# The last quarter of the second MLP matrix by Strassen's seven products, two layers on one core

### What is the reference?

```python
for l in range(DEPTH):
    u = rms_norm(x, norm1_w[l])
    ...                                   # three branches, gates
    x = x + mixed @ w_o[l]
    h = rms_norm(x, norm2_w[l])
    x = x + jnp.square(jax.nn.relu(h @ w_up[l])) @ w_down[l]   # w_up 1024x4096, w_down 4096x1024
```

### Which lines change?

The last quarter becomes Strassen's scheme as well: 14 units dn42 to dn55 in place of db0 to db3 and da0 to da3, with its sums of blocks on VectorE. In the last quarter the product with index 3 is added straight into two blocks of x (not into a sum of products), and the folds of the other product sums come later in VectorE's list. UT4 to UT7 now stand between dn53 and dn54. The order of the words in the lists of ScalarE and VectorE is new throughout the MLP; the order of the stores at the end follows the new order of the blocks.

```diff
-TOKEN_KINDS = ("kva", "sq", "gv", "gr", "wa", "wb", "db", "da")
+TOKEN_KINDS = ("kva", "sq", "gv", "gr", "wa", "wb")
...
-       + ([f"dn{14 * q + i}" for i in range(PRODUCTS * PAIRS)] if q < QUARTERS - 1 else
-          [f"{half}{i}" for half in ("db", "da") for i in range(4)])]
+       + [f"dn{14 * q + i}" for i in range(PRODUCTS * PAIRS)]]
...
-dn30 dn31 dn32 dn33 dn34 dn35 dn36 dn37 dn38 dn39 dn40 dn41 up24 up25 up26 up27 up28 up29 up30 up31 db0 db1 db2 db3
-da0.01 UT4 UT5 UT6 UT7 da0.23 da1 da2 da3""".split()
+dn30 dn31 dn32 dn33 dn34 dn35 dn36 dn37 dn38 dn39 dn40 dn41 up24 up25 up26 up27 up28 up29 up30 up31 dn42 dn43 dn44
+dn45 dn46 dn47 dn48 dn49 dn50 dn51 dn52 dn53 UT4 UT5 UT6 UT7 dn54 dn55""".split()
...
-hl25 fo6 fo7 +up30 hl26 +up31 hl27 +db0 hl28 +db1 hl29 +db2 hl30 +db3 hl31 +da0 +da1 +da2 ry0 ry1 ry2 ry3 +da3 UT4 UT5
-UT6 UT7 +gq0 +gq1 +gk0 rz0 rz1 rz2 rz3""".split()
+hl23 tc5 rs36 +dn40 rs37 +dn41 rs38 +up24 +up25 rs39 +up26 fo7 ta6 rs41 +up27 rs40 +up28 fo6 hl24 +up29 +up30 hl25 ta7
+df3 +up31 hl26 hl27 dl3 su12 +dn42 hl28 sl12 tb6 su13 +dn43 sl13 tb7 +dn44 su14 hl29 hl30 sl14 su15 +dn45 hl31 sl15
+rs42 rs43 +dn46 fo1 +dn47 rs44 rs45 +dn48 td6 +dn49 td7 rs46 +dn50 +dn51 rs47 rs49 +dn52 +dn53 tc6 rs48 fo3 fo4 fo2
+rs50 rs51 tc7 +dn54 fo0 +dn55 UT4 +gq0 rs52 UT5 UT6 rs53 UT7 +gq1 fo5 rs54 rs55 +gk0""".split()
...
-X_TILES = [(_t, _half) for _half in (1, 0) for _t in range(TT)]
+X_TILES = [(0, 1), (2, 1), (1, 1), (3, 1), (0, 0), (1, 0), (2, 0), (3, 0)]
...
                 def down_sums(q, place, t):
 
-                    i = PRODUCT[place]
+                    i, last = PRODUCT[place], q == QUARTERS - 1
                     a, free = tile_ready(dve, l, f"p{PRODUCTS * q + place}", t)
                     if i in (1, 5, 6):
                         row, half = {1: (0, 0), 5: (0, 1), 6: (1, 0)}[i]
                         scaled_into_x(row, t, half, a[:]).then_inc(free, 1)
+                        if last and i != 5:
+                            V.drain().then_inc(x_upd, 1)
+                        return
+                    if last and i == 3:
+                        scaled_into_x(0, t, 1, a[:])
+                        scaled_into_x(1, t, 1, a[:]).then_inc(free, 1)
+                        V.drain().then_inc(x_upd, 2)
                         return
```

More of the change, by code:

```diff
@@ L86 @@
 dn15 dn16 dn17 dn18 dn19 dn20 dn21 dn22 dn23 dn24 dn25 dn26 dn27 up16 up17 up18 up19 up20 up21 up22 up23 dn28 dn29
-dn30 dn31 dn32 dn33 dn34 dn35 dn36 dn37 dn38 dn39 dn40 dn41 up24 up25 up26 up27 up28 up29 up30 up31 db0 db1 db2 db3
-da0.01 UT4 UT5 UT6 UT7 da0.23 da1 da2 da3""".split()
-ACT_LATE = """+wa3 +wb0 +wb1 +wb2 +wb3 V0 V1 V2 V3 +up0 +up1 +up2 sq0 sq1 +up3 sq2 V4 V5 V6 V7 sq3 +up4 rl0 hh0 +up5 rl1 +up6 rl2
-hh1 rl3 hh2 hh3 +up7 dh0 +dn0 rl4 hh4 sh0 rl5 +dn1 hh5 sh1 +dn2 rl6 hh6 rl7 +dn3 sh2 +dn4 sh3 +dn5 hh7 +dn6 +dn7 +dn8
@@ L93 @@
[L93 to L109, removed]
@@ L110 @@
-hl25 fo6 fo7 +up30 hl26 +up31 hl27 +db0 hl28 +db1 hl29 +db2 hl30 +db3 hl31 +da0 +da1 +da2 ry0 ry1 ry2 ry3 +da3 UT4 UT5
-UT6 UT7 +gq0 +gq1 +gk0 rz0 rz1 rz2 rz3""".split()
+dn30 dn31 dn32 dn33 dn34 dn35 dn36 dn37 dn38 dn39 dn40 dn41 up24 up25 up26 up27 up28 up29 up30 up31 dn42 dn43 dn44
+dn45 dn46 dn47 dn48 dn49 dn50 dn51 dn52 dn53 UT4 UT5 UT6 UT7 dn54 dn55""".split()
+ACT_LATE = """+wa3 +wb0 +wb1 V0 +wb2 +wb3 V1 V2 V3 +up0 +up1 sq0 +up2 V4 V5 sq1 V6 +up3 V7 sq2 sq3 +up4 rl0 rl1 hh0 +up5 +up6 rl2
@@ new lines @@
+hh1 hh2 rl3 +up7 dh0 rl4 +dn0 hh3 sh0 hh4 rl5 +dn1 hh5 rl6 sh1 +dn2 hh6 rl7 +dn3 sh2 sh3 +dn4 +dn5 hh7 +dn6 +dn7 +dn8
++dn9 +dn10 +dn11 +dn12 +dn13 +up8 +up9 +up10 +up11 rl8 hh8 +up12 rl9 rl10 hh9 +up13 hh10 +up14 rl11 +up15 hh11 dh1
+rl12 +dn14 hh12 sh4 +dn15 rl13 hh13 rl14 sh5 +dn16 sh6 rl15 +dn17 +dn18 sh7 hh14 +dn19 +dn20 hh15 +dn21 +dn22 +dn23
++dn24 +dn25 +dn26 +dn27 +up16 +up17 +up18 +up19 rl16 +up20 hh16 rl17 rl18 hh17 hh18 +up21 +up22 +up23 rl19 hh19 dh2
+rl20 +dn28 sh8 hh20 +dn29 rl21 sh9 rl22 hh21 +dn30 hh22 rl23 +dn31 +dn32 sh10 +dn33 sh11 +dn34 +dn35 +dn36 +dn37 +dn38
@@ new lines @@
++dn39 hh23 +dn40 +dn41 +up24 +up25 +up26 rl24 +up27 hh24 rl25 hh25 +up28 +up29 +up30 rl26 rl27 hh26 +up31 hh27 dh3
+rl28 +dn42 hh28 sh12 rl29 +dn43 hh29 sh13 +dn44 rl30 hh30 sh14 rl31 +dn45 hh31 sh15 +dn46 +dn47 +dn48 +dn49 +dn50
++dn51 +dn52 +dn53 +dn54 +dn55 +gq0 UT4 +gq1 UT5 UT6 +gk0 UT7""".split()
+DVE_LATE = """+wa3 ra0 +wb0 ra1 +wb1 ra2 ra3 V0 +wb2 +wb3 V1 +up0 V2 +up1 V3 rb0 ta0 rb1 rb2 +up2 rb3 +up3 V4 V5 V6 V7 +up4 RM hl0
++up5 +up6 ta1 df0 +up7 hl1 hl2 dl0 su0 +dn0 tb0 hl3 hl4 su1 +dn1 hl5 tb1 su2 +dn2 sl0 sl1 su3 hl6 +dn3 sl2 rs0 +dn4
@@ new lines @@
+rs1 sl3 +dn5 +dn6 rs2 td0 +dn7 rs3 +dn8 td1 rs5 rs4 +dn9 rs6 rs7 hl7 +dn10 tc0 +dn11 rs8 +dn12 tc1 rs9 +dn13 rs10 +up8
++up9 +up10 +up11 rs11 rs13 hl8 ta2 rs12 +up12 +up13 ta3 hl9 df1 hl10 +up14 +up15 dl1 su4 +dn14 hl11 tb2 +dn15 sl4 hl12
+tb3 su5 hl13 su6 +dn16 sl5 sl6 su7 +dn17 +dn18 td2 rs15 rs14 +dn19 sl7 td3 +dn20 rs16 rs17 hl14 rs18 +dn21 rs19 +dn22
+hl15 +dn23 +dn24 rs21 rs20 tc2 rs22 +dn25 tc3 +dn26 rs23 +dn27 +up16 rs24 rs25 rs27 +up17 ta4 rs26 +up18 +up19 ta5
+hl16 +up20 hl17 hl18 +up21 +up22 df2 +up23 hl19 dl2 su8 sl8 +dn28 tb4 su9 +dn29 tb5 su10 sl9 hl20 hl21 hl22 +dn30 su11
@@ new lines @@
++dn31 sl10 +dn32 rs29 +dn33 rs28 td4 sl11 rs30 +dn34 +dn35 rs31 rs33 rs32 td5 +dn36 +dn37 +dn38 rs35 rs34 tc4 +dn39
+hl23 tc5 rs36 +dn40 rs37 +dn41 rs38 +up24 +up25 rs39 +up26 fo7 ta6 rs41 +up27 rs40 +up28 fo6 hl24 +up29 +up30 hl25 ta7
+df3 +up31 hl26 hl27 dl3 su12 +dn42 hl28 sl12 tb6 su13 +dn43 sl13 tb7 +dn44 su14 hl29 hl30 sl14 su15 +dn45 hl31 sl15
+rs42 rs43 +dn46 fo1 +dn47 rs44 rs45 +dn48 td6 +dn49 td7 rs46 +dn50 +dn51 rs47 rs49 +dn52 +dn53 tc6 rs48 fo3 fo4 fo2
+rs50 rs51 tc7 +dn54 fo0 +dn55 UT4 +gq0 rs52 UT5 UT6 rs53 UT7 +gq1 fo5 rs54 rs55 +gk0""".split()
@@ L266, in hybrid_trunk @@
         h11 = [at("hidden_11_hi", 56, [BK, 2 * P], f32r), at("hidden_11_lo", 58, [BK, 2 * P], f32r)]
-        hq = [at("hidden_last_hi", 56, [KT, SEQ], f32r), at("hidden_last_lo", 48, [KT, SEQ], f32r)]
         h2 = [at("hidden_12_22_hi", 60, [BK, SEQ], f32r), at("hidden_12_22_lo", 52, [BK, SEQ], f32r)]
@@ L384, in raw_view @@
                 return down_block(i // 2, i % 2)
-            if kind in ("da", "db"):
-                return down[i % 2][:, :, i // 2, SEQ * (kind == "db"):SEQ * (kind == "db") + SEQ]
             slot = SLAB[u] % 2
@@ L574, in product @@
                 i, key = PRODUCT[place], f"p{PRODUCTS * q + place}"
-                n, m = l * QUARTERS + q, l * (QUARTERS - 1) + q
+                n = l * QUARTERS + q
                 h, lo = wh_rows[unit_at(l, u) % SPLIT], wl_rows[unit_at(l, u) % SPLIT]
@@ L578, in product @@
                     pe.wait_ge(lo_done, unit_at(l, u) + 1)
-                    ready, first = ((hid_ready, 8 * n), (hid_ready, 8 * n + 4), (sums_ready, 4 * m), (sums_ready, 4 * m),
-                                    (diff_ready, 4 * m), (sums_ready, 4 * m), (hid_ready, 8 * n + 4))[i]
+                    ready, first = ((hid_ready, 8 * n), (hid_ready, 8 * n + 4), (sums_ready, 4 * n), (sums_ready, 4 * n),
+                                    (diff_ready, 4 * n), (sums_ready, 4 * n), (hid_ready, 8 * n + 4))[i]
                     pe.wait_ge(ready, first + 2 * pair + 2)
@@ L787, in _ @@
                         product(l, word, pieces)
-                    elif kind in ("db", "da"):
-                        token_unit(l, word, hq[0], hq[1], pieces, hid_ready, lambda k: 8 * ((l + 1) * QUARTERS - 1) + k + 1)
                     elif l < DEPTH - 1:
@@ L816, in split_high @@
                         act.wait_ge({2: b11_summed, 3: b22_summed, 4: b12_summed, 6: b21_summed}[i],
-                                    2 * (l * (QUARTERS - 1) + q) + pair + 1)
-                elif u[0] == "d":
-                    act.wait_ge(down_full[step_of(u)[1] % 2], (l + 1) * QUARTERS * 32)
+                                    2 * (l * QUARTERS + q) + pair + 1)
                 else:
@@ L1015, in _ @@
                     elif kind == "hh":
-                        if q == QUARTERS - 1:
-                            nc.scalar.activation(hq[0][:, k, :], hid[:, k, :], ACT.Copy).then_inc(hid_hi, 1)
-                        elif k < BK:
+                        if k < BK:
                             nc.scalar.activation(h11[0][:, k, :], hid[:, k, 0:2 * P], ACT.Copy).then_inc(hid_hi, 1)
@@ L1022, in _ @@
                     elif kind == "dh":
-                        act.wait_ge(diff_val, l * (QUARTERS - 1) + i + 1)
+                        act.wait_ge(diff_val, l * QUARTERS + i + 1)
                         nc.scalar.activation(hd[0][:], hd_sum[:], ACT.Copy).then_inc(diff_hi, 1)
                     elif kind == "sh":
-                        act.wait_ge(sums_val, l * (QUARTERS - 1) * BK + i + 1)
+                        act.wait_ge(sums_val, l * QUARTERS * BK + i + 1)
                         nc.scalar.activation(hs[0][:, i % BK], hs_sum[:, i % BK], ACT.Copy).then_inc(sums_hi, 1)
@@ L1475, in _ @@
```

(4 more changed lines are left out.)

### What did one profiled run look like?

One profiled execution on the slowest core, in us unless ns is written; L12 is line 12 of the kernel. 1 busy time (PEld: TensorE's weight loads), 2 busy tenths in 40 slices (PEclk: granted clock), 3 DMA queues, 4 the chain that ended last, 5 costly groups with the idle time before them and its releaser, 6 DMA issues.

```text
span 1587.5 us, 21133 instructions
## 1 busy us (share of the span) xinstructions
PE 1575.3 (99%) x7576; PEld 1293.4 (81%) x7576; DVE 1011.7 (64%) x1431; ACT 724.0 (46%) x1109; POOL 0.2 (0%) x4
## 2 busy tenths in 40 slices
PE   8999999999999999999999999999999999999999
PEld 7877778888888888888887777788888888888887
DVE  5577774554456868696356776655455587787952
ACT  5557552323337363645345566432233464636350
POOL 0000000000000000000000000000000000000000
PEclk9999999999999999999999999999999999999999
DMA  6321222333351322323022212133323514141401
GB/s 225 112 81 54 84 76 80 106 107 102 108 188 54 124 89 106 107 86 131 9 72 98 89 54 81 53 107 106 106 80 106 186 54 163 50 159 54 156 4 53
DMA packets 109319, 153.22 MB, mean 97 GB/s; under 512 B 5120, under 2 KB 81440, under 8 KB 109216
## 3 DMA queue, kind: packets, MB, share of 16 engines
q1 hardware_dynamic: 108496, 151.27, 28.7%
q10 hardware_dynamic: 720, 0.61, 0.1%
HBM read 149.77 MB, written 2.10 MB: 96 GB/s over the span
## 4 chain that ended last, share of the span: by engine, by line
PE 95%; DVE 2%; ACT 1%; DMA 1%; issue 0%; SPq 0%; DVEq 0%; ACTq 0%
PE acc L541 19%; PE acc L543 19%; PE acc L542 19%; PE acc L563 6%; PE acc L565 6%; PE acc L564 6%; PE acc L592 5%; PE acc L594 5%; PE acc L593 5%; PE bank L729 1%; PE bank L748 1%; PE bank L740 1%; DMA raw<-in_w_in_dram 1%; PE bank L609 1%; DVE wl_rows L1051 1%; PE bank L701 0%
## 5 line engine op out<-in xcount | busy, mean ns | idle before, releaser
L541 PE MATMUL acc<-uh,wh 128*128 128x512 f32 x1152 | 452.8, 393 | 4.1 <-DVEq L1145 4.0
L543 PE MATMUL acc<-uh,wl 128*128 128x512 f32 x1152 | 449.1, 390 | 0.0
L542 PE MATMUL acc<-ul,wh 128*128 128x512 f32 x1152 | 449.1, 390 | 0.0
L541 PEld LDWEIGHTS acc<-uh,wh 128*128 128x128 f32 x1152 | 216.6, 188 | 53.7 <-issue 5.4
L827 ACT ACTIVATE wh<-raw 128x1024 fp32r<-128x1024 f32 x142 | 150.5, 1060 | 230.8 <-PE acc L543 151.3
L543 PEld LDWEIGHTS acc<-uh,wl 128*128 128x128 f32 x1152 | 216.6, 188 | 45.7
L542 PEld LDWEIGHTS acc<-ul,wh 128*128 128x128 f32 x1152 | 216.8, 188 | 44.1
L1051 DVE TENSOR_TENSOR wl<-raw,wh 128x1024 fp32r<-128x1024 f32 x142 | 174.0, 1225 | 82.4 <-ACT wh L827 71.4
L827 ACT ACTIVATE wh_rows<-raw_down 128x1024 fp32r<-128x1024 f32 x100 | 106.2, 1062 | 134.4 <-PE acc L594 35.2
L1051 DVE TENSOR_TENSOR wl_rows<-raw_down,wh_rows 128x1024 fp32r<-128x1024 f32 x100 | 122.5, 1225 | 59.3 <-ACT wh_rows L827 51.6
L1081 DVE TENSOR_TENSOR gate_tanh<-acc,rsqrt_rows 128x512 f32<-128x512 f32 x48 | 33.2, 691 | 116.2 <-PE acc L543 116.0
(11 more groups left out here) (235 smaller groups left out, 2449.1 us busy)
## 6 DMA issues: line engine op xcount, KB each, us to landing
raw<-in_w_in_dram SPq DMA_DIRECT2D x39, 1024.0 KB, 5.2
raw<-in_w_up_dram SPq DMA_DIRECT2D x32, 1024.0 KB, 5.7
raw_down<-in_w_down_dram SPq DMA_DIRECT2D x32, 1024.0 KB, 8.6
raw_branch<-in_w_in_dram SPq DMA_DIRECT2D x12, 1024.0 KB, 5.0
raw_branch<-in_w_branch_dram SPq DMA_DIRECT2D x12, 1024.0 KB, 5.0
raw_branch<-in_w_o_dram SPq DMA_DIRECT2D x8, 1024.0 KB, 5.0
x_tokens<-in_x_dram SPq DMA_DIRECT2D x8, 256.0 KB, 8.1
raw_kv<-in_w_in_dram SPq DMA_DIRECT2D x4, 512.0 KB, 4.8
```

What stands on the lines that cost most here:

```text
L541: nc.tensor.matmul(a[:], wh[slot][:, k, :], right_h, start=at_k == 0, stop=False)
L542: nc.tensor.matmul(a[:], wh[slot][:, k, :], right_l, start=False, stop=False)
L543: last = nc.tensor.matmul(a[:], wl[slot][:, k, :], right_h, start=False, stop=at_k == n - 1)
```

### How fast was the old version?

| | |
|---|---|
| profiled execution, span | 1587.5 us |
| median of the timed runs | 1588.47 us |
| TensorE (PE) busy | 1575.3 us, 99% |
| VectorE (DVE) busy | 1011.7 us, 64% |
| ScalarE (ACT) busy | 724.0 us, 46% |
| chain that ended last | PE 95%, DVE 2%, ACT 1%, DMA 1% |
| DMA engines | 28.7% of the span on the main queue |

### What happened to the run time?

The edit hardly moved the run time (+0.47%).

The changed kernel takes 1595.9 us against 1588.56 us beside it: ratio 1.0047, 95% interval 1.0033 to 1.0061. It is slower by 7.3 us, where a gain of 7.9 us was forecast. In the profiled executions the span went from 1587.5 to 1594.0 us. On its page TensorE is busy for 1568.7 us, 6.6 less, but it now does nothing for 25.3 us (1594.0 - 1568.7) in place of 12.2. VectorE went from 1011.7 to 1077.5 us of work, 33 us more per layer, as estimated.

The account below looks back on a forecast made before the run. TensorE was taken to bound the kernel where the change acts: 1588.5 - 10.9 (matmuls saved) + 3 (waiting for late splits and at the layer boundary) = 1580.6 us, range 1577.4 to 1584.5.

Parts of the forecast that it names:

- The saving: Last quarter's products on TensorE: 24 fewer matmuls in each of two layers, 48 x 0.2266 = 10.9 us off the path.
- The amount of work added to VectorE: VectorE, per layer: more splits, sums of weight blocks, hidden-block work and updates, some 34 us in all.
- About 74 of 81.7 remain afterwards: it still fits: VectorE in the last quarter: about 74 us of work in 81.7 us after the change, nearly full but fitting.
- The third quarter as proof that a nearly full VectorE does no harm: Third quarter's products: VectorE works 34.35 of 37.90 us and does not yet make TensorE wait.
- that term of the sum: Waiting added to TensorE's path: 1 us per layer for late splits and 1 us at the layer boundary, 3 us.
- The tail "stays": End of the kernel: unchanged, one update of 0.75 us after the last matmul, then the stores.
- The way to the other side: VectorE 6 us behind its splits in each layer, all products wait: 12 us of waiting, 1589.6 us; slower 0.03.

### Why was the prediction wrong?

**The main cause.** The kernel became slower because in each layer VectorE gets, at the end of the last quarter, more work than fits beside TensorE's. In the second layer, from the end of the eighth of 14 units on, TensorE has six units left, 16.3 us of matmuls, and VectorE has 25.6 us to go (23.13 us of instructions, the rest small gaps), 1.9 of them left over from the units before. What cannot overlap there, and shorter waits at the boundary between the layers, lengthened TensorE's path by 8.4 us in the first layer and 9.0 in the second, and 17.4 us outweigh 10.9 us of saved matmuls. With six folds (the additions of product sums to each other and to x) left out, about 8.7 us of VectorE per layer, the kernel took 1580.56 us, 15.3 less than the changed kernel and 8.0 less than the kernel before.

**The saving: right.** Twenty-four matmuls fewer per layer at 0.2266 us were said to take 10.9 us from the path. In the changed kernel the first 96 matmuls of the last quarter's products take 21.7 us, which is that rate. With the six folds left out 8.0 us of gain show, and waits remain (1.7 us of them behind VectorE's splits and reads of accumulators).

**The amount of work added to VectorE: right.** Some 34 us per layer were forecast, 33 were measured (1077.5 - 1011.7 in two layers). For the last quarter 74 us were forecast, and 73.8 measured (31.95 + 41.85).

**"About 74 of 81.7 remain afterwards: it still fits": wrong, and this is the step that failed.** The forecast weighed VectorE's work against the whole last quarter, up units and products together, and charged 1 us per layer for late splits. But work can't be moved freely in that stretch. Among the up units of the second layer's last quarter, between 1505 and 1523 us, VectorE still idled 7.5 us (2.35 and 3.77 for weights, 1.39 for hidden values), and at the end it had 25.6 us against 16.3. The runs show how far apart the two are: leaving out four early sums of weight blocks (4.9 us per layer) gave 3.2 us in all, 1.6 per layer, and VectorE idled instead; leaving out two late ones (2.45 us per layer, 2.6 with the gaps) gave 5.0 us in all, nearly all of it.

**The third quarter as proof that a nearly full VectorE does no harm: wrong.** There it works for 34.35 of 37.90 us and TensorE doesn't wait. But the third quarter isn't finished when its products are: the last reads of its accumulators and all folds stand in the next quarter's up units, where VectorE has room (27.62 of 43.60 us are work). The last quarter has no such successor. Its folds, reads and updates have to be over before x is complete, that is before the next layer's transposes or before the last stores. The forecast named the folds as a burden and charged 3 us for it and the boundary in all; that term of the sum came out at 17.4 us.

**The tail "stays": wrong by about 1 us.** From the start of the last matmul to the end of the span it was 3.7 us (1583.81 to 1587.5) and is 4.5 us (1589.47 to 1594.0). The last update starts 0.2 us later behind that matmul, as the last two updates stand behind a fold, and the rest, 0.6 us, lies between its end and the end of the span, where the last store goes out. Why that part is longer no run shows.

**The way to the other side.** The forecast gave 6 us of delay per layer, 1589.6 us, as the way in which the kernel would be slower, and put 0.03 on it. That was the mechanism in the main. It wasn't all products that waited, though, but those of the last six units and the first work of the next layer, and the size was 8.4 and 9.0 us.

**It wasn't the place of these splits in the list.** With the splits of the last two units moved ahead of three folds in the second layer, TensorE's last matmul started 5.7 us earlier, and the kernel took 1596.0 us, as long as without that. Making TensorE wait less didn't help, as VectorE, which is never idle for more than 0.5 us from 1524 us on, ended last anyway. Other orders, and this one in the first layer, were not tried.

**Beside the Trainium skill.** Its page "VectorE: DVE Perf Modes", section "The TRN2 errata — SBUF-src ops pay a fixed extra latency per instruction", gives (N + 151)/0.96 ns for an fp32 tensor_tensor add of N elements. By that, an estimate for 1024 elements is 1224 ns and for 512 elements 691; the trace agrees, with 1225 and 688 to 692. The profile before had the same prices (1225 and 1226 ns for splits and sums, 751 for updates); what the forecast didn't do was to add them up for the late work alone.

### What carries over to other kernels?

When a change saves work on the busiest engine by giving sums to another one, compare the two engines from each point behind which the sums can't start, and above all from the last such point to the end: an average over the quarter hid 9 us here. The last of several like stages isn't like the others, since what the earlier ones leave over runs under their successor. And before moving a split that an engine waits for, look at whether the engine that makes it is ever idle behind it. Here it wasn't, and of what was tried only less late work helped.

### What was not expected of the hardware?

A wait cost TensorE more than its length. In the second layer it stood still from 1578.4 to 1582.76 us before the second-last of the last quarter's units, and in the window 1582.70 to 1585.50 the granted clock was 0.50 (1.2 GHz): the starts of the next seven matmuls lie 0.60, five times 0.42 to 0.43, and 0.31 us apart in place of 0.2266. From 1582.76 to 1585.80 that is 3.04 us for what takes 1.59 at the higher clock, 1.45 us on top of the wait. With four early sums of weight blocks left out the granted clock was 0.50 as well behind a wait of 4.32 us, and with two late ones left out behind a wait of 3.1 us. At the layer boundary of the changed kernel, behind waits of 1.7, 0.7 and 1.0 us, the clock stayed at 1.00. The program's time doesn't show the 1.45 us: with the splits of the last two units moved ahead of three folds, the wait was gone and the clock was 1.00 from 1573 to 1584 us, and the kernel took 1596.0 us all the same, since VectorE ended last. The Trainium skill, "TensorE: Matmul & The Clock Gate", section "Wait — 56ns, not 53.3ns?", gives 426.7 ns from start to start for 512 columns at the lower clock, and the trace agrees. For the higher clock it gives 215.7 ns; here the measured 226.6 ns decides.
